# Small diagonal blocks on 32x32 tiles, and two column tiles in the last level, in the chunk inverse of a gated DeltaNet step

## The edit

In level 16 each product becomes four matmuls per chunk, each with a 32x32 stationary block on its own diagonal tile of the array and 16 moving columns (32 matmuls instead of 8, 64 records instead of 16). In level 32 it becomes two per chunk, each on a 32x32 tile off the diagonal or on it, with 32 moving columns (16 instead of 8, 32 records instead of 16). The VectorE steps between them touch 16 or 32 columns per chunk instead of 64, level 32 needs no mask, and its result is a copy instead of an addition. The last level keeps its 16 records for a product, but chunks 0 to 3 and 4 to 7 alternate between the two column tiles, the output goes to bank 3, and ScalarE evicts each product with two instructions instead of one. The warm-up matmuls at the start alternate between two places of their bank.

```diff
--- before.py
+++ after.py
@@ -109,7 +109,7 @@
 
 
 KEPT = P + 12 * HB + 4 * KT + 1
-PRE = 2 * P + 2 * 64 + P + 2 * HB
+PRE = 2 * P + NC + P + 2 * HB
 
 
 def state_step(step):
@@ -237,8 +237,8 @@
         q_raw = sb(pa, "q_raw", [P, QW])
         stage = sb(pa, "stage", [P, NSTAGE, CUT])
         pre = sb(pa, "pre", [P, PRE])
-        mask, level, sums, par = split_columns(pre, (2 * P, 2 * 64, P, 2 * HB))
-        mask, level = (x.rearrange("p (a b) -> p a b", a=2) for x in (mask, level))
+        mask, odd_rows, sums, par = split_columns(pre, (2 * P, NC, P, 2 * HB))
+        mask = mask.rearrange("p (a b) -> p a b", a=2)
         w_ba_fr = sb(pa, "w_ba_fr", [P, KT, 4 * HB], FR)
         NA = NC + 1
         ba_x = sb(pa, "ba_x", [P, NA, 2 * HB])
@@ -325,8 +325,8 @@
 
         def pe_warm(n):
 
-            for _ in range(n):
-                nc.tensor.matmul(bank(5, 0, P), ones[:], ones[:], start=True, stop=True)
+            for i in range(n):
+                nc.tensor.matmul(bank(5, P * (i % 2), P), ones[:], ones[:], start=True, stop=True)
 
         def pe_norm_first(pe):
 
@@ -412,6 +412,14 @@
         def odd(x, s):
 
             return x.rearrange("p c (b t s) -> p c b t s", t=2, s=s)[:, :, :, 1]
+
+        def even_odd(b):
+
+            return slice(64 * b, 64 * b + 32), slice(64 * b + 32, 64 * b + 64)
+
+        def five(n):
+
+            return bank(5, 0, n * NC).rearrange("p (c n) -> p c n", c=NC)
 
         def late(h):
 
@@ -461,37 +469,53 @@
                         last = nc.tensor.matmul(bank(3 + b, P * p, P), kh[:, c], kh[:, c], start=True, stop=True)
                     last.then_inc(T["gram"].sem, 1)
             u = u_inv[h % 2]
-            for s, now, ev, x, tn, first, src in ((16, "w16", "t_ev", "x16", "t16", T_INV + invert + 2, u_base),
-                                                  (32, "w32", "u32_ev", "x32", "t32", T_INV + invert + 8, u)):
-                n_b = P // (2 * s)
-                if t == first:
-                    wait(pe, T[ev], h, 1)
-                    if s == 16:
-                        pe.wait_ge(base_back, 16 * NB * (h + 1))
-                        wait(pe, T["bounded"], after, 3)
-                    t_even = t_inv[:].rearrange("p c (b t s) -> p c b t s", t=2, s=s)
-                    for c in range(NC):
-                        last = nc.tensor.matmul(bank(5, 64 * c, 64), n_T[:, c], t_even[:, c, :, 0],
+            first = T_INV + invert + 2
+            if t == first:
+                wait(pe, T["t_ev"], h, 1)
+                pe.wait_ge(base_back, 16 * NB * (h + 1))
+                wait(pe, T["bounded"], after, 3)
+                for c in range(NC):
+                    for b in range(4):
+                        r = slice(32 * b, 32 * b + 32)
+                        last = nc.tensor.matmul(five(16)[r, c], n_T[r, c, r], t_inv[r, c, 32 * b:32 * b + 16],
                                                 start=True, stop=True)
-                    last.then_inc(T[now].sem, 1)
-                if t == first + 2:
-                    wait(pe, T[now + "_ev"], h, 1)
-                    for c in range(NC):
-                        last = nc.tensor.matmul(bank(5, 64 * c, 64), src[:, c], w_off[:, c], start=True, stop=True)
-                    last.then_inc(T[x].sem, 1)
+                last.then_inc(T["w16"].sem, 1)
+            if t == first + 2:
+                wait(pe, T["w16_ev"], h, 1)
+                for c in range(NC):
+                    for b in range(4):
+                        r = slice(32 * b, 32 * b + 32)
+                        last = nc.tensor.matmul(five(16)[r, c], u_base[r, c, r], w_off[r, c, :16], start=True, stop=True)
+                last.then_inc(T["x16"].sem, 1)
+            if t == first + 6:
+                wait(pe, T["u32_ev"], h, 1)
+                for c in range(NC):
+                    for b in range(2):
+                        e, o_ = even_odd(b)
+                        last = nc.tensor.matmul(five(32)[o_, c], n_T[e, c, o_], t_inv[e, c, e], start=True, stop=True)
+                last.then_inc(T["w32"].sem, 1)
+            if t == first + 8:
+                wait(pe, T["w32_ev"], h, 1)
+                for c in range(NC):
+                    for b in range(2):
+                        e, o_ = even_odd(b)
+                        last = nc.tensor.matmul(five(32)[o_, c], u[o_, c, o_], w_off[o_, c, :32], start=True, stop=True)
+                last.then_inc(T["x32"].sem, 1)
             half = (slice(0, 64), slice(64, P))
             if t == T_INV + invert + 12:
                 wait(pe, T["t32"], h, 1)
-                for c in range(NC):
-                    last = nc.tensor.matmul(bank(5, 64 * c, 64)[half[1]], n_T[half[0], c, half[1]],
-                                            t_inv[half[0], c, half[0]], start=True, stop=True)
+                for c in range(NC // 2):
+                    for c, to in ((c, half[1]), (c + NC // 2, half[0])):
+                        last = nc.tensor.matmul(bank(3, 64 * c, 64)[to], n_T[half[0], c, half[1]],
+                                                t_inv[half[0], c, half[0]], start=True, stop=True)
                 last.then_inc(T["w64"].sem, 1)
             if t == T_INV + invert + 14:
                 wait(pe, T["w64_ev"], h, 1)
                 wait(pe, T["u64_ev"], h, 1)
-                for c in range(NC):
-                    last = nc.tensor.matmul(bank(5, 64 * c, 64)[half[0]], w_off[half[1], c],
-                                            u[half[1], c, half[1]], start=True, stop=True)
+                for c in range(NC // 2):
+                    for c, to in ((c, half[0]), (c + NC // 2, half[1])):
+                        last = nc.tensor.matmul(bank(3, 64 * c, 64)[to], w_off[half[1], c],
+                                                u[half[1], c, half[1]], start=True, stop=True)
                 last.then_inc(T["u128"].sem, 1)
 
         def pe_chain(pe, h, t):
@@ -700,13 +724,16 @@
             half = (slice(0, 64), slice(64, P))
             if t == T_INV + invert + 12:
                 wait(act, T["w64"], h, 1)
-                nc.scalar.activation(w_off[half[1]], bank(5).rearrange("p (c n) -> p c n", c=NC)[half[1]],
-                                     ACT.Copy).then_inc(T["w64_ev"].sem, 1)
+                for cs, at in ((slice(0, NC // 2), half[1]), (slice(NC // 2, NC), half[0])):
+                    last = nc.scalar.activation(w_off[half[1], cs], bank(3).rearrange("p (c n) -> p c n", c=NC)[at, cs],
+                                                ACT.Copy)
+                last.then_inc(T["w64_ev"].sem, 1)
             if t == T_INV + invert + 14:
                 wait(act, T["u128"], h, 1)
-                nc.scalar.activation(u_inv[h % 2][half[0], :, half[1]],
-                                     bank(5).rearrange("p (c n) -> p c n", c=NC)[half[0]],
-                                     ACT.Copy).then_inc(T["u_done"].sem, 1)
+                for cs, at in ((slice(0, NC // 2), half[0]), (slice(NC // 2, NC), half[1])):
+                    last = nc.scalar.activation(u_inv[h % 2][half[0], cs, half[1]],
+                                                bank(3).rearrange("p (c n) -> p c n", c=NC)[at, cs], ACT.Copy)
+                last.then_inc(T["u_done"].sem, 1)
 
         def act_chain(act, h, t):
             c, n = divmod(t - C_FIRST, C_STEP)
@@ -889,25 +916,30 @@
                 if h:
                     wait(v, T["w64"], h - 1, 1)
                 turn_blocks(t_inv, u_base).then_inc(T["t_ev"].sem, 1)
-            five = bank(5).rearrange("p (c n) -> p c n", c=NC)
-            for i, (s, now, x, tn, first) in enumerate(((16, "w16", "x16", "t16", T_INV + invert + 2),
-                                                        (32, "w32", "x32", "t32", T_INV + invert + 8))):
-                if t == first:
-                    wait(v, T[now], h, 1)
-                    if s == 16 and h:
-                        wait(v, T["u128"], h - 1, 1)
-                    nc.vector.tensor_tensor(w_off[:], five, level[:, i].unsqueeze(1).to_broadcast([P, NC, 64]),
-                                            ALU.mult).then_inc(T[now + "_ev"].sem, 1)
-                if t == first + 2:
-                    wait(v, T[x], h, 1)
-                    even = t_inv[:].rearrange("p c (b t s) -> p c b t s", t=2, s=s)[:, :, :, 0]
-                    nc.vector.tensor_tensor(even, five.rearrange("p c (b s) -> p c b s", s=s), even,
-                                            ALU.add).then_inc(T[tn].sem, 1)
+            if t == T_INV + invert + 2:
+                wait(v, T["w16"], h, 1)
+                if h:
+                    wait(v, T["u128"], h - 1, 1)
+                nc.vector.tensor_tensor(w_off[:, :, :16], five(16), odd_rows.unsqueeze(2).to_broadcast([P, NC, 16]),
+                                        ALU.mult).then_inc(T["w16_ev"].sem, 1)
+            if t == T_INV + invert + 4:
+                wait(v, T["x16"], h, 1)
+                for b in range(4):
```

(27 more changed lines are left out.)

## The program it belongs to

```python
decay = jnp.exp(jnp.where(tril, gc[..., :, None] - gc[..., None, :], -jnp.inf))
A = jnp.where(strict, jnp.einsum('bhncd,bhnmd->bhncm', kb, k) * decay, 0.0)
eye = jnp.eye(C, dtype=f32)
T = lax.linalg.triangular_solve(A + eye, jnp.broadcast_to(eye, A.shape), left_side=True,
                                lower=True, unit_diagonal=True)
u = T @ vb
w = T @ (kb * jnp.exp(gc)[..., None])
```

## Where the time went without the edit

| | before |
|---|---|
| time, median of 2 runs | 808.03 us (799.71 to 816.35) |
| the profiled execution: its time | 799.71 us |
| its span, slowest core | 797.5 us (cores 784.5 to 797.5) |
| PE busy, share of the span | 765.9 us, 96% |
| PE weight loads busy | 729.3 us, 91% |
| DVE busy | 379.7 us, 48% |
| ACT busy | 290.9 us, 36% |
| chain that ended last, by engine | PE 70%; DVE 13%; ACT 6%; DMA 5%; issue 4% |
| product matmuls of the two lower levels, records | 512 (L474 x256, L480 x256) |
| matmuls of the last level, records | 256 (L486 x128, L493 x128) |

### Profiler output for the unedited kernel

One profiled execution on the slowest core, in us unless ns is written; L12 is line 12 of the kernel. 1 busy time (PEld: TensorE's weight loads), 2 busy tenths in 40 slices (PEclk: granted clock), 3 DMA queues, 4 the chain that ended last, 5 costly groups with the idle time before them and its releaser, 6 DMA issues.

```text
span 797.5 us, 14483 instructions; the slowest of 8 cores (784.5 to 797.5 us)
## 1 busy us (share of the span) xinstructions
PE 765.9 (96%) x5826; PEld 729.3 (91%) x5826; DVE 379.7 (48%) x974; ACT 290.9 (36%) x724; POOL 31.2 (4%) x18
## 2 busy tenths in 40 slices
PE   8999979999999999999999999999999999999996
PEld 8888969899999999999999999898988899999996
DVE  4677755658676666767754432125323132222101
ACT  5537442635437263453712232242423412200111
POOL 0020101020111102010000000000000000000000
PEclk9999989999999999999999999999979999999999
DMA  9301030111111121011323234799923386888880
GB/s 268 126 2 53 12 82 8 60 35 34 31 35 57 35 60 34 11 52 58 105 51 87 74 117 114 222 300 341 324 99 126 108 285 230 262 296 292 296 293 29
DMA packets 48731, 101.70 MB, mean 128 GB/s; under 512 B 22292, under 2 KB 26648, under 8 KB 48024
## 3 DMA queue, kind: packets, MB, share of 16 engines
q1 hardware_dynamic: 48088, 98.23, 38.8%
q10 hardware_dynamic: 576, 2.54, 0.9%
HBM read 94.07 MB, written 6.67 MB: 126 GB/s over the span
## 4 chain that ended last, share of the span: by engine, by line
PE 70%; DVE 13%; ACT 6%; DMA 5%; issue 4%; SPq 1%; DVEq 0%; ACTq 0%
PE ps L1618 19%; PE ps L321 6%; PE ps L322 6%; PE ps L323 6%; PE ps L1234 5%; PE ps L474 4%; PE ps L480 4%; DMA ring_c<-in_w 2%; DVE base L880 2%; DVE prod L876 2%; PE ps L1300 2%; PE ps L461 2%; ACT n_T L680 2%; DVE kT L824 2%; PE ps L1328 2%
## 5 line engine op out<-in xcount | busy, mean ns | idle before, releaser
L321 PE MATMUL ps<-hT_hi,w_lo 128*128 128x342 f32 (+3 forms) x576 | 203.1, 353 | 1.3 <-DVE hT_lo L769 1.1
L322 PE MATMUL ps<-hT_lo,w_hi 128*128 128x342 f32 (+3 forms) x576 | 182.5, 317 | 0.0
L323 PE MATMUL ps<-hT_hi,w_hi 128*128 128x342 f32 (+3 forms) x576 | 182.0, 316 | 0.0
L321 PEld LDWEIGHTS ps<-hT_hi,w_lo 128*128 128x128 f32 x576 | 109.5, 190 | 4.1 <-issue 1.8
L322 PEld LDWEIGHTS ps<-hT_lo,w_hi 128*128 128x128 f32 x576 | 109.5, 190 | 0.7
L323 PEld LDWEIGHTS ps<-hT_hi,w_hi 128*128 128x128 f32 x576 | 108.9, 189 | 0.0
L726 ACT ACTIVATE v_dec<-ps,cold 128x128 f32<-128x128 f32 x64 | 23.5, 367 | 92.0 <-PE ps L519 92.0
L824 DVE SCALAR_TENSOR_TENSOR kT<-raw,kept,kT 128x324 f32<-128x324 f32 (+2 forms) x72 | 45.8, 636 | 15.4 <-ACT raw L650 13.9
L734 POOL TENSOR_TENSOR w_lo<-ring_a,w_hi 128x1024 fp32r<-128x1024 f32 x12 | 28.7, 2391 | 272.8 <-ACT w_hi L583 272.8
L824 DVE SCALAR_TENSOR_TENSOR vT<-raw,kept,vT 128x324 f32<-128x324 f32 (+2 forms) x63 | 35.3, 570 | 5.2 <-ACT raw L650 4.0
L1618 PE MATMUL ps<-h,kT 128*128 128x130 f32 x320 | 37.6, 275 | 0.0
(11 more groups left out here) (315 smaller groups left out, 1363.5 us busy)
## 6 DMA issues: line engine op xcount, KB each, us to landing
kT<-in_w SPq DMA_DIRECT2D x49, 512.0 KB, 5.0
ring_c<-in_w SPq DMA_DIRECT2D x48, 512.0 KB, 5.1
ring_a<-in_w SPq DMA_DIRECT2D x40, 512.0 KB, 4.4
vT<-in_w SPq DMA_DIRECT2D x13, 512.0 KB, 4.8
x_buf<-in_x SPq DMA_DIRECT2D x3, 1368.0 KB, 12.8
bias<-in_bias SPq DMA_DIRECT2D x2, 960.0 KB, 22.6
bias<-in_bias ACTq DMA_DIRECT2D x2, 960.0 KB, 9.6
out_K<-stage SPq DMA_DIRECT2D x6, 171.0 KB, 3.4
```

Of the source, the lines that this page charges most:

```text
L321: nc.tensor.matmul(out, w_l, x_h, start=start, stop=False)
L322: nc.tensor.matmul(out, w_h, x_l, start=False, stop=False)
L323: return nc.tensor.matmul(out, w_h, x_h, start=False, stop=stop)
```

## Timing with the edit

The edit saved 3.6% of the run time.

| | before | after |
|---|---|---|
| time, median | 816.53 us of 12 runs (796.0 to 851.17) | 787.24 us of 14 runs (767.02 to 837.9) |
| ratio after to before | | 0.9636, 95% interval 0.9602 to 0.9669 |
| span of core 4 in its profile | 785.1 us | 754.1 us |
| PE busy, slowest core | 765.9 us | 748.9 us |
| DVE busy, slowest core | 379.7 us | 375.9 us |

The change makes the kernel 3.6% faster.

A forecast was written before the change was run, and what follows sets the result against it. TensorE was taken to bound both phases. Level 16 loses 0.3 us a head, level 32 wins 1.5, the last level 0.4: 1.6 a head, 13 for eight, with perhaps 1 from VectorE; 799.7 becomes 786 us, range 774 to 799.

The forecast's parts named there:

- That TensorE bounds the first phase: From 200 to 250 us TensorE was taken as busy 48.5 of 50 us, VectorE 33.5, ScalarE 25.0.
- what counts is how long each group holds it: Each small group's cost is TensorE time from its start to the next projection matmul's: 1.70 us for a lower-level product.
- the second phase passes the saving on: The second phase is also bounded by TensorE, so the first phase's saving should reach the end.
- the 128 stationary columns set the pace of the old products: Lower-level and Gram products both hold TensorE 1.70 us, with 64 and 128 moving columns, so stationary columns set the pace.
- the price of a record on a 32x32 tile that differs from the last one: In the lower levels, 28 to 30 ns a record, put between 25 and 67 ns; one load can hide behind another matmul.
- level 16 was forecast to lose 0.3 us a head: Level 16, 64 records a product: 1.86 us instead of 1.70, twice a head, 0.3 us lost.
- level 32 was forecast at 1.5: Level 32, 32 records a product: 0.93 us instead of 1.70, twice a head, 1.5 us won.
- The last level was forecast to go from 67 to 55 ns a record: In the last level the load may hide behind the other column tile: 0.2 us won, twice, 0.4 a head.
- one term that the forecast put at nothing: The gap ahead of each small lower-level group; the prediction names no change in it.
- one that had the wrong sign: VectorE's shorter steps between the products lie mostly in slack and may save 1 us.
- The rival of 40 ns a record and more: A tile switch waits for the array to drain; a head loses 1 us: 808 us. Over 2% slower had chance 0.05.
- The rival on the fast side: Small tiles run at the 25 ns floor and column tiles truly overlap: 778 us. Over 2% faster had chance 0.38.

## Afterwards

### Why the prediction was right in its direction and low in its size

The main cause of the measured outcome, a ratio of 0.9636, is that small matmuls on different tiles of the array run beside each other. Records with a 32x32 stationary block follow each other after 8.7 ns on average when four tiles take turns, and after 16 ns when two do. With the loops of the two lower levels swapped, so that one tile gets its eight chunks in a row, they follow each other after 31 to 32 ns within a tile. The kernel then takes 795.96 us, beside 795.87 us for the kernel before (the fastest execution of each), and a head takes 46.7 us, against 47.2 before and 43.55 with the change. Of the 5.2 us a head that the products got shorter, the taking of turns is 3.1 in the lower levels and 0.9 in the last level; the narrower operands alone are 1.1. The swapped kernel keeps 2.0 us of shorter products, but 1.5 us a head go to longer gaps and waits, and those stay.

At the measured ratio 799.7 us becomes 770.6 us, below the stated range of 774 to 799, and a gain of 3.6% is not the outcome that got the best chance (within 2%, 0.57) but the next (over 2% faster, 0.38). The median of 787.24 us after the change lies close to the 786 us only by chance: it belongs beside the median before, 816.53 us, and not beside 799.7.

Point by point:

- That TensorE bounds the first phase, and that what counts is how long each group holds it, was right. With the loops swapped, the products took 3.1 us a head more than in the changed kernel, and so did the head. With the change the head's period fell by 3.7 us, and core 4's saving at the end of the first phase (30.1 us) is nearly that of its whole span (31.0 us). That the second phase passes the saving on was right.
- That the 128 stationary columns set the pace of the old products (108 ns) was borne out: with 64 the pace was 61 ns, with 32 on one tile 31 to 32 ns, whether 16 or 32 columns were moving. The rows of the tile shrank with its columns in these runs. Where they did not, in a group of the second phase with 128 rows and four stationary columns, the pace is about 25 ns, which points to the columns; but that group has one moving column too, and no run changed the stationary columns alone.
- The step that failed is the price of a record on a 32x32 tile that differs from the last one: 28 to 30 ns. It was put together from rows in which each record was on the tile of the one before. That is nearly the price on one tile, as the swap shows (31 to 32 ns), and it was laid on tiles that rotate, with only the load hidden. In fact the matmuls overlap as well. So level 16 was forecast to lose 0.3 us a head and won 2.1 of product time, and level 32 was forecast at 1.5 and gave 2.2. The Trainium skill, "TensorE: Matmul & The Clock Gate", section "Part 3: Packing small matmuls — row/col tiling", says that matmuls on different 32x32 tiles run at the same time; the trace agrees in kind, with 8.7 ns against 31. The Trainium skill says on the same page, section "Wait — 56ns, not 53.3ns?", that start-to-start never drops below about 25 ns however small N is; the 31 to 32 ns on one tile agree, the 8.7 and 16 ns on rotating tiles do not, and the measurement decides.
- The last level was forecast to go from 67 to 55 ns a record (the time that the product holds TensorE, over its 16 records), 0.4 us a head. Alternating column tiles brought that to 38 ns, the pace inside the group from 61 to 31 ns, and product time fell by 0.9 us a head. With all chunks of the last level in one column tile again, in the same new bank, the product was back at 1.08 us, so the bank did not do it. But the head lost only 0.2 us by that, as TensorE waited less for VectorE at the two recurrence steps that follow.
- Together the products were forecast to save 1.6 us a head and saved 5.2. That the forecast of 786 us from 799.7 (a ratio of 0.983) is not further off is luck: 1.5 us a head came back, in one term that the forecast put at nothing and one that had the wrong sign. The first is the gap ahead of each small group of the lower levels, which grew from 0.22 to 0.31 us. The second is VectorE. Its shorter steps were to save 1 us in all; instead PE's waits for the state update of the recurrence grew from 4.1 to 8.6 us and those for `neg_r`, an operand of the recurrence's product with the inverse, from 2.3 to 3.0. Three of the four VectorE steps between the products are shorter (284, 424 and 418 ns, each 691 before), but the addition of level 16 became four instructions of 287 ns, one for each block of 32 partitions, and sits ahead of the state update. With level 16 put back whole, one addition included, the wait for the state update was back at 4.1 us; with only the loops swapped, and the products as long as 1.82 and 1.02 us, it stayed at 7.7. So it is VectorE's order that makes the wait, four additions and then the block transpose ahead of the update, and not the shorter products. With the block transpose alone moved behind that update, the head took another 0.8 us less and the ratio to the kernel before was 0.9543 (0.9471 to 0.9614).
- The rival of 40 ns a record and more, a switch that drains the array, did not happen inside a group. Ahead of a group there is a cost of that kind, but it is 0.09 us more than ahead of the old full-array groups.
- The rival on the fast side, 25 ns a record with column tiles that truly overlap, came nearest: the column tiles do overlap. By its own prices it saves 0.2, 1.8 and 1.1 us a head, 3.1 in all, which gives about 775 us and not the 778 that it was put at. It too priced a record on rotating tiles as one after another, and had neither the gaps nor the waits.

Left open: whether the gap ahead of a group is a change of tile size or a wait of the load. It goes with the tile, as it was 0.22 us again with level 16 put back on the full array, but the two were not separated.

### What to carry to other kernels

When a product uses only diagonal blocks, price small tiles by how often the same tile comes back, not by the number of matmuls: here four times the records took 0.4 of the time, and only because consecutive matmuls went to different tiles. So put the loop over tiles inside the loop over the batch. Then look at the other engines again: the small outputs turned one VectorE addition into four, their queue became a wait on TensorE, and moving one transpose won 0.8 us a head.

### What the runs showed of the hardware that was not expected

- Fp32 records on different 32x32 tiles start 8.7 ns apart on average with four tiles in turn and 16 ns apart with two. For one tile that is a record every 35 and 32 ns, nearly the 31 to 32 ns that a tile takes when it works alone. With two tiles the records of the trace come in pairs 6 or 7 ns apart, a pair every 32 ns: starts at 166.656 and 166.662 us, then at 166.688 and 166.695.
- Two 64x64 tiles in the same rows of the array but in different columns overlap as well: 31 ns a record against 61 in one. The Trainium skill, "TensorE: Matmul & The Clock Gate", section "Part 3: Packing small matmuls — row/col tiling", says that weight loads overlap with matmuls in flight only when the rows differ; here the rows were the same, each matmul had its own weights, and the pace still halved, so the measurement decides.
- Narrow partition ranges save little on VectorE: an addition on 32 partitions x 128 elements took 287 ns, the step on 128 partitions x 128 elements 284 ns. The first adds to an operand in SBUF, the second multiplies by a mask. These are the two groups after the change:

```profile
L930 DVE TENSOR_TENSOR t_inv<-ps,t_inv 32x128 f32<-32x128 f32 x32 | 9.2, 287 | 8.9 <-PE ps L488 8.6
...
L923 DVE TENSOR_TENSOR w_off<-ps,pre 128x128 f32<-128x128 f32 x8 | 2.3, 284 | 1.5 <-PE ps L480 1.4
```
